# The second layer's last feed-forward by seven-product pairs, with the state-space set-up moved around it

## The chip, the core and the metric

The kernel runs on one core of a Trainium2 chip, in one launch. The metric is device time in microseconds (us), the median of three runs. The engines are TensorE (PE: matmuls; PEld: its weight loads), VectorE (DVE), ScalarE (ACT), GpSimd (POOL) and SyncE (SP, which issues most DMAs). They run side by side and wait for each other through semaphores.

## The reference, cut to what matters

Two transformer blocks follow each other. The first has two layers; each layer is a feed-forward, a mixer (latent attention and a gated recurrence, merged, times `w_out`), and a second feed-forward. The second block takes its result through a state-space branch, a sparse attention branch and one more feed-forward.

```python
def swiglu(x, w_gu, w_down):
    gate, up = jnp.split(x @ w_gu, 2, axis=-1)
    return (jax.nn.silu(gate) * up) @ w_down
...
    for l in range(DEPTH):
        h = h + 0.5 * swiglu(rms_norm(h, ffn1_norm[l]), ffn1_w_gu[l], ffn1_w_down[l])
...
        h = h + merged @ w_out[l]
        h = h + 0.5 * swiglu(rms_norm(h, ffn2_norm[l]), ffn2_w_gu[l], ffn2_w_down[l])
    return rms_norm(h, final_norm)[:, N_META:]
...
    dt = jnp.exp(log_dt.astype(jnp.float32))[:, None]
    mag = jnp.exp(ar * dt)
    abar_r = mag * jnp.cos(ai * dt)
    abar_i = mag * jnp.sin(ai * dt)
    den = ar * ar + ai * ai
    nr = abar_r - 1.0
    coef_r = (nr * ar + abar_i * ai) / den
    coef_i = (abar_i * ar - nr * ai) / den
```

The width is 1024 and the feed-forward's hidden width 2816. There are 528 tokens (16 of them meta tokens, 512 real); from the second layer's `w_out` on only the 512 real ones are kept. Everything is float32.

## The kernel before

**Units.** Every product of a weight matrix with the tokens is cut into units of 128 output channels. A unit has up to 8 tiles of 128x128 weights. SP loads them into one of four `raw` buffers (`load`); ACT copies them to the rounded float32r half `wh` (`hi`, L1286), three units ahead of the one that PE works on (`ahead`, AHEAD = 3); POOL subtracts to get the rest, `wl` (`split`, L581, one instruction, or four of 128x256 where `kp=2`). PE forms three terms per tile: wh with the tokens' high half, wh with their low half, then, at the end of the unit, wl with the high half (`gemm`, L720 for 512 columns, L722 for two times 264). The last term waits for the unit's `split_done`. Two PSUM pairs take the units in turn, so a unit can start once DVE has evacuated the one two before it.

**A residual step.** After `w_out` (`wo` on PE) and after a feed-forward, DVE adds the unit in PSUM to hT (`add_residual`, L1816); ACT squares it and makes the high half xh for the next norm (L1299, L1300), then copies the weights of three units on; DVE adds the squares (L1805) and makes the low half xl (L1806). The next product's first unit waits for xl tile by tile, and its norm is summed on PE after the last (`norm_sum`, L749). `residual_twice` is the same for the end of the first block, with two sums of squares (L1829 to L1839).

**Feed-forwards.** There are five. Four of them use `ffn_w`: the first 4 of the 22 hidden tiles are made plainly; for each of the other 18 a `turn` makes gate and up together as a 2 by 2 block product with 7 half-size products in place of 8 (Strassen's scheme in Winograd's form). A product is 4 weight tiles by half the tokens, three terms each, so a turn has 84 matmuls of 256 columns (L780) where two plain units have 48 of 512. DVE makes the sums of weights (`w_sums`, `w_sums_lo`), of tokens (`w_tokens`, `w_tlo`) and of products. Down units of 4 tiles are put into most turns; the last 8 down units, of 6 tiles (W_TAIL, units from W_END on), follow, the first two of them interleaved. The fifth, the second layer's second feed-forward, uses the plain `ffn`: three segments of 8, 8 and 6 hidden tiles, each followed by its 8 down units.

**The state-space set-up.** The plain feed-forward also carries the discretisation of the second block's state space. DVE works it off in pieces (`discretise`, a generator), one behind some down units of the first two segments (`s5_tables` says which). ACT's exponentials and sines stand there too, and the four DMAs of B and C on ACT's queue. DVE's last piece sets `coef_ok`. POOL's `tables(0)` waits for it and then makes the first of four groups of tables in nine steps, one after each split of the third segment's 12 gate and up units. Each engine runs its instructions in the order written; a wait holds all that stands behind it on that engine.

Of the kernel before, what the change touches and what calls it, by code (L numbers as in the profile page):

```python
# [24 lines left out]
ALU = mybir.AluOpType  # L25
ACT = mybir.ActivationFunctionType
AX = mybir.AxisListType.X
P = 128
# [16 lines left out]
SEGS = (8, 8, 6)  # L45
# [6 lines left out]


FFN_UNITS = 2 * FT + KD * len(SEGS)

# [21 lines left out]
B2 = LAYER + U_F2 + FFN_UNITS  # L77
# [7 lines left out]
FFN_KT = [kt for nf in SEGS for kt in [KD] * (2 * nf) + [nf] * KD]  # L85
MIX_KT = W_KT + [KD] * 6 + [KQ] * 6 + [KKV] * 8 + [KD] * 32 + [4] * 16 + [KD] * 8
KT1 = (MIX_KT + W_KT, MIX_KT + FFN_KT)
KT2 = [KD] * 29 + [4] * 20 + [KD] * 8 + W_KT
assert len(KT1[0]) == LAYER
# [47 lines left out]
def build(nc, a, out):  # L137
    with ExitStack() as ctx:
# [151 lines left out]
        s5c = R[:, 8608:9120].rearrange("p (n g) -> p n g", n=16)  # L290
        Cr, Ci, Dr, Di = (R[:, 9120 + 512 * i:9632 + 512 * i].rearrange("p (g c) -> p g c", g=GRP) for i in range(4))
        Br, Bi = (R[:, 512 * i:512 * i + 512].rearrange("p (g c) -> p g c", g=GRP) for i in range(2))
        ANG, ang_t = R[:, 1024:2176], R[:, 2176:3328]
# [185 lines left out]
        def _(sp):  # L479
# [14 lines left out]
            def ffn(l, ub, gate, up, down, up0):  # L494
                f0, k = 0, ub
                for nf in SEGS:
                    with sp.Fori(0, nf // 2) as i:
                        for j in range(2):
                            f, kj = f0 + j, k + 2 * j
                            load(l, kj, cols(gate, l, 0, KD, f * P + i * (2 * P)), KD, i)  # L500
                            load(l, kj + 1, cols(up, l, 0, KD, up0 + f * P + i * (2 * P)), KD, i)
                    k += 2 * nf
                    with sp.Fori(0, KD // 4) as i:
                        for j in range(4):
                            load(l, k + j, cols(down, l, f0, nf, j * P + i * (4 * P)), nf, i)
                    k += KD
                    f0 += nf

# [29 lines left out]
            for l in range(DEPTH):  # L538
# [16 lines left out]
                (ffn_w, ffn)[l](l, U_F2, a["ffn2_w_gu"], a["ffn2_w_gu"], a["ffn2_w_down"], DFF)  # L555
# [13 lines left out]
        def _(pool):  # L569
# [45 lines left out]
            def ffn(l, ub, beside):  # L615
                k = ub
                for g, nf in enumerate(SEGS):
                    if g == len(SEGS) - 1:
                        for j in range(2 * nf):
                            split(l, k + j, KD)  # L620
                            next(beside, None)
                    else:
                        run(l, k, [KD] * 4, nf // 2)
                    run(l, k + 2 * nf, [nf] * 4, KD // 4)
                    k += 2 * nf + KD
# [44 lines left out]
            ffn(DEPTH - 1, U_F2, tab[0])  # L670
            for _ in tab[0]:
                pass
# [23 lines left out]
            ffn_w(None, U_F3, 3)  # L696
# [5 lines left out]
        def _(pe):  # L702
# [134 lines left out]

            def ffn(l, ub, fi, x0, T, nrm):

                th = T // 2  # L840
                k, f0 = ub, 0
                for g, nf in enumerate(SEGS):
                    peel = 0
                    if g == 0:
                        peel = 1
                        for j in range(4 * peel):
                            gemm(l, k + j, KD, (xh, xl), th,
                                 ready=(lambda kk: (S["x_ready"], x0 + kk + 1)) if j == 0 else None,
                                 sums=((norm_sum, (nrm, T)),) if j == 0 else None)
                    with pe.Fori(0, nf // 2 - peel) as i:  # L850
                        for j in range(4):
                            gemm(l, k + 4 * peel + j, KD, (xh, xl), th, i)
                    k += 2 * nf
                    with pe.Fori(0, KD // 4) as i:
                        for j in range(4):
                            gemm(l, k + j, nf, (ah, al), th, i,
                                 ready=(lambda kk, f0=f0: (S["a_ready"], fi * FT + f0 + kk + 1)) if j == 0 else None)
                    k += KD
                    f0 += nf
# [125 lines left out]
            for l in range(DEPTH):  # L985
# [145 lines left out]
                if l < DEPTH - 1:  # L1131
                    ffn_w(l, U_F2, l * 2 + 1, xb + KD + KQ + KKV, T, xb + 2 * KD + KQ + KKV, 1)
                else:
                    ffn(l, U_F2, l * 2 + 1, xb + KD + KQ + KKV, T, xb + 2 * KD + KQ + KKV)
# [134 lines left out]
            ffn_w(None, U_F3, 2 * DEPTH, x2, SEQ, x2 + KD, 3)  # L1269
# [5 lines left out]
        def _(act):  # L1275
# [12 lines left out]
            def ahead(l, k, i=0, turns=1):  # L1288

                kts = KT2 if l is None else KT1[l] + W_KT[:AHEAD]  # L1290
# [97 lines left out]
            def ffn(l, ub, fi, T, nrm, gain, last, hook):  # L1388
                k, f0 = ub, 0
                for g, nf in enumerate(SEGS):  # L1390
                    def turn(i, turns, k=k, f0=f0):
                        for j in range(2):
# [1281 lines left out]
```

## Time and profile before

| | |
|---|---|
| time, median of 3 runs (lowest to highest) | 3209.92 us (3209.78 to 3214.49) |
| profiled execution: its time, and its span from first to last instruction | 3215.99 us, 3214.2 us |
| granted TensorE clock, mean | 0.994 of full speed |
| busy share of the span: PE, PEld, DVE, ACT, POOL | 97%, 89%, 66%, 38%, 42% |

The profile is one execution. Times in its views are microseconds from the span's start. A timeline row has start, duration, engine, line of the kernel, operation, the names of what is written and read, the shape, the count of instructions merged into it, and in brackets the idle time of the engine before it and what ended that. A window row has the stretch and its length, then busy time and count of PE, PEld, DVE, ACT and POOL, then the granted TensorE clock, the DMA engines' busy share, and GB/s. Matmuls overlap, so a single one's duration is longer than its pace.

### The profile page before, as it was taken

The numbers are of one execution on the slowest core, as the hardware profiler recorded it, in microseconds if no ns is written. First come the engines' busy times: TensorE is split into PE (matmuls) and PEld (weight loads), VectorE is DVE, ScalarE is ACT, GpSimd is POOL, SyncE is SP. The second block draws the span as 40 slices with busy tenths as digits, with TensorE's granted clock in tenths as the row PEclk, the third lists the DMA queues.
The fourth block names the chain that finished last, engine by engine and source line by source line (L and its number), as shares of the span: only waits on it lengthen the run. The fifth ranks groups of instructions, "written<-read, shape, count | busy, mean of one in ns | idle before, by whom it ended". The sixth has DMA issues, their size and how long they took to land.

```text
span 3214.2 us, 56292 instructions
## 1 busy us (share of the span) xinstructions
PE 3124.9 (97%) x21348; PEld 2854.8 (89%) x21348; DVE 2122.7 (66%) x2968; ACT 1214.5 (38%) x1824; POOL 1350.3 (42%) x960
## 2 busy tenths in 40 slices
PE   7999999999999999999999999999999999999999
PEld 7999989999999999999999888788887777788997
DVE  7888652467588886888662467533235678658885
ACT  4344443322344444444343322332324434344442
POOL 3444442233644444444442132644455552344443
PEclk9999999999999999999999999999999999999999
DMA  4333322123333333333322133333333533233333
GB/s 133 93 92 102 93 70 60 50 87 124 99 87 98 99 100 89 94 100 100 88 81 66 47 89 121 99 95 108 94 93 89 112 105 114 66 92 98 102 98 95
DMA packets 545926, 299.03 MB, mean 93 GB/s; under 512 B 24336, under 2 KB 529680, under 8 KB 545616
## 3 DMA queue, kind: packets, MB, share of 16 engines
q1 hardware_dynamic: 515152, 258.78, 28.3%
q10 hardware_dynamic: 30592, 37.73, 3.7%
q8 instruction: 126, 2.06, 0.3%
q14 instruction: 56, 0.46, 0.0%
HBM read 278.37 MB, written 16.91 MB: 92 GB/s over the span
## 4 chain that ended last, share of the span: by engine, by line
PE 59%; issue 22%; POOL 8%; DVE 8%; ACT 1%; DMA 1%; ACTq 1%; POOLq 0%; DVEq 0%; SPq 0%
PE pair L720 21%; PE aux L780 20%; PE pair L722 16%; POOL wl L581 8%; DVE TL L1883 1%; DVE R L1877 1%; DVE tmp L1887 1%; DVE SL L1867 1%; DVE al L1892 1%; DMA raw<-ffn_w_gu 0%; DVE tmp L1792 0%; DMA raw<-w_ffn_gate 0%; ACTq L1670 0%; DVE R L1876 0%; PE aux L749 0%
## 5 line engine op out<-in xcount | busy, mean ns | idle before, releaser
L581 POOL TENSOR_TENSOR wl<-raw,wh 128x256 fp32r<-128x256 f32 (+3 forms) x848 | 1173.0, 1402 | 1834.2 <-ACT wh L1286 1405.0
L1286 ACT ACTIVATE wh<-raw 128x1024 fp32r<-128x1024 f32 (+4 forms) x613 | 511.9, 837 | 482.6 <-DMA raw<-ffn_w_gu 237.5
L722 PE MATMUL pair<-xh,wh 128*128 128x264 f32 x1344 | 233.3, 295 | 24.9 <-DVE xl L1806 14.8
L1816 DVE SCALAR_TENSOR_TENSOR hT<-pair,hT 128x528 f32 (+3 forms) x208 | 144.9, 697 | 168.9 <-PE pair L720 127.3
L722 PE MATMUL pair<-xl,wh 128*128 128x264 f32 x1344 | 220.6, 286 | 0.0
L720 PE MATMUL pair<-xh,wh 128*128 128x512 f32 x776 | 219.9, 405 | 0.1
L722 PE MATMUL pair<-ah,wh 128*128 128x264 f32 x1256 | 211.9, 286 | 8.2 <-DVE al L1892 3.2
L722 PEld LDWEIGHTS pair<-xh,wh 128*128 128x128 f32 x1344 | 188.9, 192 | 32.9 <-issue 12.2
L722 PE MATMUL pair<-xh,wl 128*128 128x264 f32 x1344 | 215.8, 286 | 0.8 <-POOL wl L581 0.8
L720 PE MATMUL pair<-xl,wh 128*128 128x512 f32 x776 | 212.4, 395 | 0.0
L720 PE MATMUL pair<-xh,wl 128*128 128x512 f32 x776 | 209.3, 395 | 0.3 <-POOL wl L581 0.3
L722 PE MATMUL pair<-al,wh 128*128 128x264 f32 x1256 | 208.9, 283 | 0.0
L722 PE MATMUL pair<-ah,wl 128*128 128x264 f32 x1256 | 191.3, 283 | 0.0
L722 PEld LDWEIGHTS pair<-xl,wh 128*128 128x128 f32 x1344 | 187.7, 190 | 0.0
L722 PEld LDWEIGHTS pair<-xh,wl 128*128 128x128 f32 x1344 | 185.1, 190 | 1.2 <-POOL wl L581 1.2
L722 PEld LDWEIGHTS pair<-ah,wh 128*128 128x128 f32 x1256 | 176.1, 188 | 11.1 <-ACT wh L1286 7.0
L1334 ACT ACTIVATE ah<-tmp 128x528 f32 (+3 forms) x110 | 70.7, 643 | 288.1 <-DVE tmp L1887 288.1
L720 PEld LDWEIGHTS pair<-xh,wl 128*128 128x128 f32 x776 | 146.1, 188 | 34.8 <-POOL wl L581 0.7
L720 PEld LDWEIGHTS pair<-xl,wh 128*128 128x128 f32 x776 | 146.7, 189 | 33.2 <-issue 0.2
L720 PEld LDWEIGHTS pair<-xh,wh 128*128 128x128 f32 x776 | 145.0, 190 | 35.1 <-issue 3.8
L722 PEld LDWEIGHTS pair<-al,wh 128*128 128x128 f32 x1256 | 175.3, 188 | 0.0
L722 PEld LDWEIGHTS pair<-ah,wl 128*128 128x128 f32 x1256 | 168.2, 188 | 0.0
(419 smaller groups left out, 6698.2 us busy)
## 6 DMA issues: line engine op xcount, KB each, us to landing
raw<-ffn_w_gu SPq DMA_DIRECT2D x176, 512.0 KB, 3.7
raw<-w_in SPq DMA_DIRECT2D x103, 512.0 KB, 3.8
raw<-ffn_w_down SPq DMA_DIRECT2D x96, 256.0 KB, 2.7
raw<-ffn_w_down SPq DMA_DIRECT2D x32, 384.0 KB, 3.4
raw<-w_out SPq DMA_DIRECT2D x24, 512.0 KB, 3.8
raw<-w_ffn_gate SPq DMA_DIRECT2D x22, 512.0 KB, 4.7
raw<-w_ffn_up SPq DMA_DIRECT2D x22, 512.0 KB, 3.8
gate_scratch<-gst ACTq DMA_DIRECT2D x32, 256.0 KB, 3.0
```

The source lines that it names most:

```text
L581: ins = nc.gpsimd.tensor_tensor(wl[:, k % SPL, n], raw[:, k % SPL, n], wh[:, k % SPL, n].bitcast(F32), ALU.subtract)
L720: return nc.tensor.matmul(pp[:, 0, :], wk, x[:, kk, t0:t0 + SEQ], start=first, stop=last)
L722: mm = nc.tensor.matmul(pp[:, h, 0:th], wk, x[:, kk, t0 + h * th:t0 + (h + 1) * th], start=first, stop=last)
L780: mm = nc.tensor.matmul(aux[:, b, 0:th], u(kk), y(kk), start=t == 0 and kk == 0, stop=t == 2 and kk == 3)
L1286: nc.scalar.activation(wh[:, k % SPL, n0:n], raw[:, k % SPL, n0:n], ACT.Copy).then_inc(S["split_hi"], 1)
L1334: nc.scalar.activation(ah[:, bass.ds(tile, 1), 0:T].rearrange("p o t -> p (o t)"), tm(A32, T), ACT.Copy).then_inc(S["ahi_done"], 1)
L1816: v.scalar_tensor_tensor(halves(hm, T // 2), psum_pair(k, T // 2), factor, halves(hm, T // 2), ALU.mult, ALU.add).then_inc(S["evacuated"], ...
L1867: v.tensor_tensor(SL[:, sl], ws32[x], SH[:, sl].bitcast(F32), ALU.subtract).then_inc(S["w_lo"], 1)
L1877: step(v.scalar_tensor_tensor(t2, b22, own(kk + 4), t1, ALU.mult, ALU.subtract))
L1883: v.tensor_tensor(wtl(th)[:, :, kk, :], wt32(th)[:, :, kk, :], wth(th)[:, :, kk, :].bitcast(F32), ALU.subtract).then_inc(S["w_tlo"], 1)
L1887: v.tensor_tensor(tm(A32, T), tm(SG, T), tm(US, T), ALU.mult).then_inc(S["a_done"], 1)
L1892: v.tensor_tensor(al[:, fsl, 0:T].rearrange("p o t -> p (o t)"), tm(A32, T), ah[:, fsl, 0:T].rearrange("p o t -> p (o t)").bitcast(F32), A ...
```

## The change

The plain `ffn` goes from all five engines, and the second layer's second feed-forward uses `ffn_w` like the others. The set-up moves. Its angles (five DVE pieces, two exponentials and two sines on ACT) go beside the second layer's `w_out` units, in `residual`: a DVE piece after each of the first five units. Its coefficients (six DVE pieces) go beside the eight W_END units, in `residual_twice`, one after each unit's evacuation; the DMAs of B and C go to the start of the same phase, after all products have read the buffers that they overwrite. POOL's nine table steps go after the splits of the last three W_END units (one each) and of the first three input units of the second block (two each).

On POOL:

```diff
-            def ffn_w(l, ub, fs):
+            def ffn_w(l, ub, fs, beside=None):
...
-                run(l, ub + W_END, [W_TAIL] * 4, KD // 4)
+                if beside is None:
+                    run(l, ub + W_END, [W_TAIL] * 4, KD // 4)
+                    return
+                for j in range(KD):
+                    split(l, ub + W_END + j, W_TAIL)
+                    if j >= 5:
+                        next(beside)
...
             tab = [tables(b) for b in range(4)]
-            ffn(DEPTH - 1, U_F2, tab[0])
-            for _ in tab[0]:
-                pass
+            ffn_w(DEPTH - 1, U_F2, 3, tab[0])
...
             for j in range(13):
                 split(None, U_IN2 + j, KD, kp=2)
-                if j >= 3:
-                    more(1, 1)
+                more(int(j >= 3), 1 if j >= 3 else 2)
```

On ACT (`s5_angles` is called before each unit's own work in `residual`):

```diff
+            def s5_angles(m):
+
+                if m == 0:
+                    act.wait_ge(S["s5v_in"], 16)
+                    nc.scalar.activation(s5c[:, 0, :], s5v[:, 2 * GRP:3 * GRP], ACT.Exp).then_inc(S["act_step"], 1)
+                if m == 3:
+                    act.wait_ge(S["s5_pre"], 1)
+                    nc.scalar.activation(MGE[:, :, :], MGE[:, :, :], ACT.Exp).then_inc(S["act_step"], 1)
+                if m == 6:
+                    act.wait_ge(S["s5_pre"], 2)
+                    nc.scalar.activation(ANG, ANG, ACT.Sin, scale=TWO_PI_IN).then_inc(S["act_step"], 1)
+                    nc.scalar.activation(s5c[:, 3:5, :], s5c[:, 3:5, :], ACT.Sin).then_inc(S["act_step"], 1)
...
             def residual_twice(l, ub, nrm, gain, T):
 
+                act.wait_ge(S["w_prod"], W_PAIRS * 4 * 5 + 5)
+                for dst, name in ((Br, "B_re"), (Bi, "B_im"), (Cr, "C_re"), (Ci, "C_im")):
+                    act.dma_start(dst.rearrange("p g c -> p (g c)"), a[name]).then_inc(S["s5_par"], 16)
```

On DVE:

```diff
-            def residual(l, ub, factor, t0, nrm, gain, T):
+            def residual(l, ub, factor, t0, nrm, gain, T, beside=iter(())):
                 for m in range(KD):
                     add_residual(l, ub + m, m, factor, T)
                     prep(t0 + m, hT[:, m, T1 - T:T1], gain(m), xh[:, m, 0:T], xl[:, m, 0:T], T, m == 0)
+                    if m < 5:
+                        next(beside, None)
...
                     add_residual(l, ub + m, m, factor, T)
                     if m >= 1:
                         tile(m - 1)
+                    next(coefficients, None)
                 tile(KD - 1)
...
+            def coefficients_of_steps():
+
+                dve.wait_ge(S["act_step"], 5)
+                step(v.tensor_copy(MG[:, :, :], MGE[:, :, :]))
+                step(v.tensor_copy(th8, th8e))
+                for n in range(4):
+                    step(v.tensor_tensor(PT[:, n], ang4[:, n], MGE[:, :, :], ALU.mult))
+                    if n % 2:
+                        yield
...
+                step(v.reciprocal(den, den))
+                yield
...
+                yield
+                dve.wait_ge(S["s5_par"], 64)
...
+                    if n == 0:
+                        step(ins)
+                        yield
+                ins.then_inc(S["coef_ok"], 1)
```

`angles_of_steps`, the first half of the old `discretise`, has the same instructions as before except that the last reduction to turns is done in two halves. Two copies are new in the coefficients (MG and th8), because the angles now live outside the buffer that the seven-product stage overwrites.

## Rows read from the trace of the kernel before

**Rows 1.** Page, part 1: busy time, share of the span, instructions.

```profile
PE 3124.9 (97%) x21348; PEld 2854.8 (89%) x21348; DVE 2122.7 (66%) x2968; ACT 1214.5 (38%) x1824; POOL 1350.3 (42%) x960
```

**Rows 2.** Windows: plain feed-forward, last one by seven products, first layer's second.

```profile
2082.57:2450.94 368.37, 368.06 (x1590) 298.19 (x1589) 125.97 (x193) 120.95 (x149) 174.10 (x81) 1.00 0.33 97
2852.01:3210.85 358.84, 350.64 (x2237) 313.69 (x2235) 289.14 (x331) 140.47 (x193) 151.38 (x83) 1.00 0.33 98
877.14:1243.45 366.31, 360.89 (x2958) 359.33 (x2957) 299.27 (x345) 150.68 (x208) 157.90 (x85) 1.00 0.33 95
```

**Rows 3.** Timeline of PE, first product of two turns, last feed-forward.

```profile
2916.87 0.64 PE L780 MATMUL aux<-xh,wh 128*128 128x256 f32 x4
...
2932.57 0.74 PE L780 MATMUL aux<-xh,wh 128*128 128x256 f32 x4
```

**Rows 4.** Timeline of DVE beside the second layer's output units.

```profile
2048.30 0.69 DVE L1816 SCALAR_TENSOR_TENSOR hT<-pair,hT 128x512 f32<-128x512 f32 x1 [7.52 <-PE pair L720]
...
2060.53 0.69 DVE L1816 SCALAR_TENSOR_TENSOR hT<-pair,hT 128x512 f32<-128x512 f32 x1 [1.63 <-PE pair L720]
2062.54 0.69 DVE L1805 TENSOR_TENSOR tmp<-tmp 128x512 f32<-128x512 f32 x1 [1.31 <-ACT xh L1300]
2063.15 0.74 DVE L1806 SCALAR_TENSOR_TENSOR xl<-hT,gcur,xh 128x512 fp32r<-128x512 f32 x1
...
2082.77 0.69 DVE L1816 SCALAR_TENSOR_TENSOR hT<-pair,hT 128x512 f32<-128x512 f32 x1 [2.20 <-PE pair L720]
```

**Rows 5.** Timeline of POOL there: the split of the unit three ahead.

```profile
2063.53 3.04 POOL L581 TENSOR_TENSOR wl<-raw,wh 128x256 fp32r<-128x256 f32 x4 [1.94 <-ACT wh L1286]
```

**Rows 6.** Windows: longest and shortest of the five DVE angle pieces.

```profile
2201.03:2204.65 3.62, 3.62 (x18) 2.92 (x17) 3.27 (x11) 0.36 (x1) 1.29 (x1) 1.00 0.48 145
...
2212.08:2215.10 3.02, 3.02 (x15) 2.45 (x14) 2.73 (x9) 0.00 (x0) 1.25 (x1) 1.00 0.59 174
```

**Rows 7.** Timeline of DVE, recurrence: one line beside POOL's splits and alone.

```profile
1938.52 0.95 DVE L2259 TENSOR_TENSOR tmp<-HK,tmp 128x256 f32<-128x256 f32 x1
...
1942.34 0.40 DVE L2259 TENSOR_TENSOR tmp<-HK,tmp 128x256 f32<-128x256 f32 x1
```

**Rows 8.** Timeline of POOL in the same stretch.

```profile
1938.34 3.50 POOL L581 TENSOR_TENSOR wl<-raw,wh 128x256 fp32r<-128x256 f32 x4 [1.66 <-ACT wh L1286]
```

**Rows 9.** Timeline of ACT: the sine of the angles, a table load.

```profile
2333.31 1.15 ACT L1609 ACTIVATE R<-R 128x1152 f32<-128x1152 f32 x1
...
2458.74 1.28 ACT L1305 ACT_TABLE_LOAD   x1
```

**Rows 10.** Timeline of DVE: one unit of the first block's end.

```profile
2438.63 0.69 DVE L1816 SCALAR_TENSOR_TENSOR hT<-pair,hT 128x512 f32<-128x512 f32 x1 [1.33 <-PE pair L720]
2439.24 1.01 DVE L1829 SCALAR_TENSOR_TENSOR xl<-hT,gcur,xh 128x512 fp32r<-128x512 f32 x1
2440.17 1.28 DVE L1839 TENSOR_TENSOR tmp<-tmp 128x512 f32<-128x512 f32 x2
```

**Rows 11.** Windows: the old coefficient pieces.

```profile
2339.94:2342.92 2.98, 2.98 (x15) 2.41 (x14) 2.84 (x5) 0.00 (x0) 1.15 (x1) 1.00 0.60 176
2345.57:2349.16 3.59, 3.59 (x17) 2.89 (x17) 3.07 (x16) 0.00 (x0) 0.00 (x0) 1.00 0.52 148
2351.13:2355.49 4.36, 4.36 (x20) 3.53 (x20) 4.16 (x7) 0.00 (x0) 0.00 (x0) 1.00 0.41 120
```

**Rows 12.** Timeline of POOL: two table steps, the split of a down unit.

```profile
2355.54 1.95 POOL L653 TENSOR_TENSOR con<-R 128x1024 f32<-128x1024 f32 x1 [14.45 <-DVE R L2390]
...
2364.29 2.86 POOL L659 TENSOR_TENSOR con<-con 128x1024 f32<-128x1024 f32 x1
...
2437.86 1.84 POOL L581 TENSOR_TENSOR wl<-raw,wh 128x768 fp32r<-128x768 f32 x1 [2.31 <-ACT wh L1286]
```

**Rows 13.** Windows: PE short of work in the recurrence, and the stretch after.

```profile
743.00:746.40 3.40, 1.37 (x11) 1.10 (x11) 3.15 (x8) 0.00 (x0) 0.00 (x0) 1.00 0.25 73
746.40:749.80 3.40, 3.40 (x17) 3.40 (x18) 0.93 (x2) 1.13 (x2) 0.00 (x0) 0.51 0.00 0
```

More of the change, by code:

```diff
@@ L44 @@
 FT = DFF // P
-SEGS = (8, 8, 6)
 GRP, STATE, PCH = 32, 64, 16
@@ L1386, in ffn_w, with residual @@
                 last(l, ub + W_END, nrm, gain, T)
[L1388 to L1392, printed above, removed]
-                            act.wait_ge(S["evacuated"], U(l, k + 2 * j, i) + 1 + PAIRS)
-                            nc.scalar.activation(tm(SG, T), tm(GS, T), ACT.Silu).then_inc(S["silu_done"], 1)
-                            ahead(l, k + 2 * j, i, turns)
-                            activated(fi * FT + f0 + j + i * 2, j + i * 2, T)
-                            ahead(l, k + 2 * j + 1, i, turns)
-                    peel = nf != KD
-                    with act.Fori(0, nf // 2 - peel) as i:
-                        turn(i, nf // 2 - peel)
-                    if peel:
-                        turn(nf // 2 - 1, 1)
-                    k += 2 * nf
-                    if g == len(SEGS) - 1:
-                        last(l, k, nrm, gain, T)
-                    else:
-                        for m in range(KD):
-                            ahead(l, k + m)
-                            hook(g, m)
-                    k += KD
-                    f0 += nf
-            def residual(l, ub, nrm, gain, T):
+            def s5_angles(m):
[9 more added lines that the diff above has]
+                    nc.scalar.activation(s5c[:, 3:5, :], s5c[:, 3:5, :], ACT.Sin).then_inc(S["act_step"], 1)
+            def residual(l, ub, nrm, gain, T, beside=None):
                 for m in range(KD):
+                    if beside is not None:
+                        beside(m)
                     act.wait_ge(S["evacuated"], U(l, ub + m) + 1 + PAIRS)
@@ L2119, in _, with reduce_angle @@
             inv_rms(0, T1, rstd)
+            n2 = 1 + DEPTH * NORMS
+            X2 = KD + DEPTH * TILES
+            def reduce_angle(x, t):
+                step(v.tensor_scalar(t, x, 1.0 / (2 * np.pi), MAGIC, ALU.mult, ALU.add))
+                step(v.tensor_scalar(t, t, MAGIC, None, ALU.subtract))
+                for part in (TWO_PI_HI, TWO_PI_MID, TWO_PI_LO):
+                    step(v.scalar_tensor_tensor(x, t, -part, x, ALU.mult, ALU.add))
+                return v.tensor_scalar(x, x, PI_IN, -PI_IN, ALU.min, ALU.max)
@@ new lines, in turns @@
+            def turns(y, t):
+                step(v.tensor_scalar(t, y, MAGIC, MAGIC, ALU.add, ALU.subtract))
+                return v.tensor_tensor(y, y, t, ALU.subtract)
+            ar, ai = s5v[:, 0:GRP], s5v[:, GRP:2 * GRP]
+            dt_, art, thr, cth, sth, nr, abi, den, c0_, c1_, cr, ci, th8e, thn = (s5c[:, n, :] for n in range(14))
+            kidx = con[:, C_KIDX:C_KIDX + CH + 1].unsqueeze(1).broadcast_to([P, GRP, CH + 1])
+            ang4 = ANG.rearrange("p (n g k) -> p n g k", n=4, g=GRP)
@@ L2121, in _ @@
+            angles_early, coefficients = angles_of_steps(), coefficients_of_steps()
             for l in range(DEPTH):
@@ new lines, in last @@
+                def last(k):
+                    gain = lambda m: gcur[:, 3 * KD + m:3 * KD + m + 1]
+                    if l < DEPTH - 1:
+                        residual(l, k, 0.5, xb + 2 * KD + KQ + KKV, nb + 4, gain, T)
+                    else:
+                        residual_twice(l, k, 0.5, X2 - KD, gain, SEQ)
+                ffn_w(l, U_F2, l * 2 + 1, T, 0.5, last, 2 * l + 1, lambda m: gcur[:, 2 * KD + m:2 * KD + m + 1])
+            assert next(coefficients, None) is None
+            th = SEQ // 2
```

248 lines of the change are left out of this document (61 added, 187 removed).

## The prediction

> **What bounds the kernel now.** The page's first part comes first: PE is busy in 97% of the span, every other engine in at most 66% [rows 1]. So a change is worth what it takes from PE's stream, less what it makes PE wait. The second view is a window over the feed-forward that changes, beside one over the last feed-forward, which has the same width, the same 512 tokens and the seven products already [rows 2]. The plain one takes 368.37 us with 0.31 idle (368.37 - 368.06); its 1590 matmuls go at 0.2315 us each. The seven-product one takes 358.84 us, and PE is idle in 8.20 of them. DVE is busy 289 us there against 126: what the reader is to see is that the changed stage leaves DVE little room, and that whatever rode along in the plain stage must go elsewhere. The places it goes to are read in timelines of DVE, ACT and POOL.
>
> **The products: what is removed.** A turn is the distance of its first product to the next turn's, 15.70 us [rows 3]. In it stand 24 matmuls of 512 columns for two down units (5.56 us at 0.2315), so the 84 products take 10.14. Two plain units take 48 x 0.2315 = 11.11. Eighteen turns save 18 x 0.97 = 17.5 us, and 7.9 more idle time than now (8.20 - 0.31) leaves 9.6; the two windows themselves differ by 9.53. I take **-9.5**. Should the new stage be idle only as much as the first layer's second feed-forward (366.31 - 360.89 = 5.42), it is -12.3 [rows 2]. The token sums, weight sums, splits and DMAs of the seven products are inside the window that I copy, so they cost nothing extra; their cover is the same PE stream, and where it is too thin stand the 8.20 us.
>
> **Angles beside the output units.** Here PE gives DVE a unit every 24 x 0.2315 = 5.56 us. DVE's own round is 3.36 (2060.53 to 2063.89), of which 1.31 is waiting for ACT [rows 4]. So 2.2 us are free, and a piece comes into five rounds. In their old places the five pieces took 3.02 to 3.62 with 1.25 to 1.29 of POOL's split beside them [rows 6], so about 2.1 on their own: 5.46 per round, and it would just fit. But POOL's split starts 3.0 us after the unit's evacuation [rows 4, 5], 0.4 before the piece does, and here it is four instructions, 3.04 in all. DVE and POOL then take turns: the same DVE line needs 0.95 us beside splits of this shape and 0.40 alone, and POOL's four take 3.50 [rows 7, 8]. Call w the wait per piece. DVE comes to unit 5 at 2048.30 + 5 x (5.46 + w) and to unit 7 two rounds later, at 2082.3 + 5w, where it now is at 2082.77 [rows 4]. ACT's sines stand before unit 6: a table load and a sine, 1.28 + 1.15 [rows 9], begun when ACT is through with unit 5 (3.0 after its evacuation starts), end 5.5 to 5.6 after it, while unit 6 is evacuated 4.05 after it; that adds 1.5. The first exponential is under the wait for unit 0 and the second is short; neither enters. PE hides 1.3: today the last xl is there at 2086.1 and PE comes to the norm's sum 21 matmuls (4.86) after 2082.57. The loss is 5w - 0.3. If just one DVE instruction waits for one small split, w is 0.4 and the loss 1.7; if the short instructions wait for all four (0.88 - 0.2 each), w is 2.7 and the loss 13.2. Rows 7 are the nearest: four waits of 0.55 are 2.2, less a little for pieces of fewer instructions. With w = 2.0 I take **+9.7**.
>
> The Trainium skill, GPSIMD Engine Reference, section 1, says that GpSimd's SBUF interfaces are shared with VectorE, which contends when it has two SBUF inputs or runs in a two-port mode. The trace agrees (0.95 against 0.40). By the rule alone, every instruction of the pieces contends, w is 2.7 and the whole sum +18.3 in place of the +14.8 below.
>
> **Coefficients beside the last down units.** These units have 18 matmuls, 4.17 us. Count from T, the end of unit 0. Unit 1 ends with it, unit 2 starts when unit 0 is evacuated and ends at T + 5.2, unit 5 at T + 17.7. Unit 6 would run from 17.7 to 21.9 and needs its wl after 12 matmuls, at T + 20.5. POOL's split of unit 6 is written behind the first table step, and that step behind the wait for `coef_ok`, which DVE's sixth piece sets behind the evacuation of unit 5. So the step, 1.95, and the split, 1.84 [rows 12], begin only at `coef_ok`. It cannot come before 17.7 + 0.69 + 2.3 (the low half and sums of a tile [rows 10]) + 2.2 (half of 4.36 [rows 11]) = T + 22.9; then the split ends at 26.7 and PE waits 6.2. But DVE is the slower: six evacuations 4.1, five tiles 11, and pieces of 1.8 (2.98 less the 1.15 of POOL), 0.5 for the two new copies (an estimate by their columns against these products), 3.6 and 4.4 [rows 11], 25.4 in all without a gap. The split then ends at 29.2 and PE waits 8.7. POOL's splits of units 3 to 5, in one instruction of 1.84 each, fall into this; a wait of 1.25 at each, as in rows 6, makes it 12.5, and 1.84 at each 14.2. I take **+12**, bounds 6.2 and 15. What is queued behind POOL's wait is the splits of units 6 and 7 and of the second block's input units, and for them PE waits. DVE has nothing behind it that PE needs earlier; ACT's four DMAs are issued under the interleaved first two units and land long before the fifth piece.
>
> **Tables.** With PE held at unit 6, unit 7's split comes 3.8 us later (step and split) and is needed at 4.2: covered. Then a step of 2.86 [rows 12] and the split of the first input unit, four instructions of 3.04 [rows 5], end 9.7 us after unit 6's split, and PE needs it after 6 + 18 + 14 matmuls, 8.8: **+0.9**, bounds 0 and 1.6. The second and third input unit's splits with two steps each are under PE's 5.56 us per unit and the norm's chain. POOL's steps left out of the old third segment give nothing back; they were hidden.
>
> **The clock.** Where PE did only 1.37 us of work in 3.40, the next 3.40 ran at half the clock, 1.2 GHz in place of 2.4 [rows 13]. A wait of some 12 us should do that; 3.4 us at half cost **+1.7**, bounds 0 and 3.4.
>
> **Sum.** -9.5 + 9.7 + 12 + 1.7 + 0.9 = +14.8. On the profiled execution's own 3215.99 that is 3230.8; this execution is 6.1 above the median of the runs, 3209.92, which becomes **3224.7**. The ends: -12.3 + 1.7 + 6.2 = -4.4, or 3205.5; and -9.5 + 13.2 + 15 + 3.4 + 1.6 = +23.7, or 3233.6. What this kernel's runs can tell from no change is about 0.2%, 6.4 us.
>
> **Rivals.**
> *No change to be seen.* DVE and POOL hardly meet (w = 0.4) and the coefficients come between their floor and DVE's unhindered time: -9.5 + 1.7 + 6.2 to 8.7 + 1.7 + 0.9, that is +1.0 to +3.5, some 3212. For it: rows 6 show one wait per piece, not four. Against it: rows 7 and 8.
> *Faster.* POOL never comes late to unit 6: `coef_ok` is set by T + 16.7 (20.5 - 3.8). Then -9.5 + 1.7 + 0.9 = -6.9, 3203.0. Against it: by the order of the code it stands behind unit 5's evacuation, 22.9 at the earliest, so two units' durations or the order would have to be other than I read them.
> *Slower still, by the clock.* Beside the output units PE would work 5.56 of every 7.5 us. If the clock falls there too, as behind the thin stretch of rows 13, a unit takes 11.1, and some five units lose 3.6 each, 18 more: 3243. Against it: 74% is far more work than the 40% of that row.
> The Trainium skill, TensorE: Matmul & The Clock Gate, Part 1, has the clock fall to half when PE idles; by that rule the long wait at unit 6 costs and the short ones here do not, and rows 13 agree.
>
> **How the numbers follow.** Both stalls, 3216.5 to 3234: 0.60. No change to be seen: 0.20. Faster: 0.10. By the clock: 0.10. So faster 0.10, same 0.20, slower 0.70. The likeliest gives 3224.7. From 3207 to 3234 the first two cases and little else are held, 8 in 10.
>
> **What would show it.** In the changed profile the feed-forward's turns should stand 15.7 us apart and its idle time, the end left out, be 5 to 8 us. PE should wait once for some 12 us before a wl term of the seventh down unit, ended by POOL, with POOL idle before a table step that ends on DVE's Di. In the output units PE should wait 1 to 3 us per unit for hT's evacuation, with angle pieces of 3.5 to 5 us. I am wrong if that long wait is missing, if the pieces beside the output units stay near 2.1, or if the turns are slower than 15.7.

## The result, and the profile after

The changed kernel takes 3223.78 us, the median of seven runs (3219.91 to 3228.58); the kernel before, run beside it, 3213.6 (3209.78 to 3214.49). The ratio is 1.0034, with a 95% interval from 1.0024 to 1.0044: 0.34% or 11 us slower, where +14.8 and 3224.7 were forecast. The profiled execution took 3228.58 us, with a span of 3226.5.

The page's first part of the changed kernel answers to [rows 1]. PE is busy 10.5 us less, and DVE 205 us more:

```profile
PE 3114.4 (97%) x21996; PEld 2873.6 (89%) x21996; DVE 2327.3 (72%) x3188; ACT 1251.6 (39%) x1897; POOL 1347.5 (42%) x976
```

For the stage itself one stretch is cut out of each kernel: from the first product of the second layer's third output unit, where all of them still do the same, to a small matmul behind the second block's fourth input unit, where they do so again. Windows of the kernel before: the stretch, then its first and last part (the middle one, the feed-forward, is in [rows 2]).

```profile
2049.13:2477.06 427.93, 427.47 (x1845) 346.30 (x1846) 155.80 (x226) 146.91 (x183) 214.46 (x124) 1.00 0.33 97
2049.13:2082.57 33.44, 33.44 (x144) 27.13 (x145) 14.15 (x20) 15.28 (x21) 21.36 (x22) 1.00 0.38 110
2450.94:2477.06 26.12, 25.98 (x114) 20.98 (x113) 15.68 (x13) 10.68 (x13) 19.00 (x23) 1.00 0.28 81
```

Windows of the changed kernel: the stretch, the output units, the feed-forward up to its third W_END unit, the rest of it, and the input units.

```profile
2049.63:2491.94 442.31, 414.10 (x2492) 362.43 (x2493) 364.88 (x446) 183.30 (x254) 208.01 (x136) 0.99 0.32 94
2049.63:2091.34 41.71, 34.66 (x144) 26.76 (x145) 30.33 (x55) 16.93 (x24) 18.97 (x21) 1.00 0.31 89
2091.34:2425.70 334.36, 326.06 (x2129) 293.70 (x2128) 286.32 (x328) 137.34 (x191) 144.60 (x78) 1.00 0.34 98
2425.70:2463.49 37.79, 27.02 (x109) 21.11 (x109) 30.00 (x50) 18.35 (x28) 16.63 (x9) 0.86 0.29 84
2463.49:2491.94 28.45, 26.36 (x113) 20.86 (x112) 18.23 (x15) 10.67 (x13) 27.82 (x29) 1.00 0.26 74
```

The stretch is 14.38 us longer. The output units give 41.71 - 33.44 = +8.27. Six W_END units of 18 matmuls at 0.2315 us are 25.0 us, and take 37.79: +12.8. The rest of the feed-forward is 334.36 + 25.0 against 368.37: -9.0. The input units give +2.33. In the rest of the kernel, where the code is the same, this execution is 2.1 us shorter than that of before; nothing below rests on that part.

The waits of PE stand in its timeline (rows with a wait), first at the output units, then from the third W_END unit on:

```profile
2049.63 2.10 PE L694 MATMUL pair<-mh,wh 128*128 128x512 f32 x8 [0.19 <-DVE hT L1738]
2056.48 2.09 PE L694 MATMUL pair<-mh,wh 128*128 128x512 f32 x8 [1.03 <-DVE hT L1738]
2064.07 2.09 PE L694 MATMUL pair<-mh,wh 128*128 128x512 f32 x8 [1.79 <-DVE hT L1738]
...
2085.70 2.10 PE L694 MATMUL pair<-mh,wh 128*128 128x512 f32 x8 [1.70 <-DVE hT L1738]
...
2439.89 1.64 PE L694 MATMUL pair<-ah,wh 128*128 128x512 f32 x6 [1.44 <-DVE hT L1738]
2456.52 2.93 PE L694 MATMUL pair<-ah,wl 128*128 128x512 f32 x6 [9.33 <-POOL wl L563]
...
2471.00 3.72 PE L732 MATMUL aux<-tmp,con 128*128 128x256 f32 x16 [1.81 <-DVE xl L1753]
```

Five waits of 1.0 to 1.8 us end on hT's evacuation, and one of 9.33 us, before the seventh W_END unit's last term, on POOL. What keeps DVE is in its timeline beside the third output unit, to be held against [rows 4]:

```profile
2065.84 0.74 DVE L1728 SCALAR_TENSOR_TENSOR xl<-hT,gcur,xh 128x512 fp32r<-128x512 f32 x1
2066.50 0.72 DVE L2062 TENSOR_SCALAR ybuf<-ybuf 128x32 f32<-128x32 f32 x1
2067.25 0.66 DVE L2063 COPY ybuf<-ybuf 128x32 f32<-128x32 f32 x1
2067.95 0.68 DVE L2029 TENSOR_SCALAR ybuf<-ybuf 128x64 f32<-128x64 f32 x1
2068.66 0.66 DVE L2030 TENSOR_SCALAR ybuf<-ybuf 128x64 f32<-128x64 f32 x1
2069.36 0.74 DVE L2032 SCALAR_TENSOR_TENSOR ybuf<-ybuf 128x64 f32<-128x64 f32 x3
2070.14 0.19 DVE L2033 TENSOR_SCALAR ybuf<-ybuf 128x64 f32<-128x64 f32 x1
2070.36 0.69 DVE L1738 SCALAR_TENSOR_TENSOR hT<-pair,hT 128x512 f32<-128x512 f32 x1
```

POOL's four small splits run beside them, in POOL's timeline:

```profile
2066.23 3.04 POOL L563 TENSOR_TENSOR wl<-raw,wh 128x256 fp32r<-128x256 f32 x4 [4.54 <-ACT wh L1234]
```

Four instructions of 32 and 64 columns take 0.66 to 0.72 us beside the splits, and one of the same kind 0.19 when they are over, at 2069.27. And POOL itself, at the long wait:

```profile
2436.52 1.85 POOL L563 TENSOR_TENSOR wl<-raw,wh 128x768 fp32r<-128x768 f32 x1 [3.75 <-ACT wh L1234]
2452.66 1.93 POOL L629 TENSOR_TENSOR con<-R 128x1024 f32<-128x1024 f32 x1 [14.29 <-DVE R L2101]
2454.66 1.80 POOL L563 TENSOR_TENSOR wl<-raw,wh 128x768 fp32r<-128x768 f32 x1
```

It waits 14.29 us for DVE's last coefficient, makes the table step, and then the split that PE waits for.

### The profile page after: what moved, and what is told of

The parts are those of the page before. It is cut to its first block, busy times and chain, and to the rows that moved or that the text cites. A ratio compares the mean times of both kernels' runs of the same rounds, so it can differ in the third digit from the quotient of the medians.

```text
span 3226.5 us, 58142 instructions
## 1 busy us (share of the span) xinstructions
PE 3114.4 (97%) x21996; PEld 2873.6 (89%) x21996; DVE 2327.3 (72%) x3188; ACT 1251.6 (39%) x1897; POOL 1347.5 (42%) x976
## 4 chain that ended last, share of the span: by engine, by line
PE 56%; issue 22%; DVE 10%; POOL 8%; ACT 2%; DMA 1%; ACTq 1%; POOLq 0%; DVEq 0%; SPq 0%
PE aux L754 25%; PE pair L696 16%; PE pair L694 12%; POOL wl L563 8%; DVE R L1802 1%; DVE TL L1808 1%; DVE tmp L1812 1%; DVE SL L1792 1%; DMA raw<-ffn_w_gu 1%; DVE al L1817 1%; DVE tmp L1714 1%; DVE hT L1738 1%; DVE tmp L1844 0%; DVE R L1801 0%; DVE tmp L1841 0%
## 5 line engine op out<-in xcount | busy, mean ns | idle before, releaser
L563 POOL TENSOR_TENSOR wl<-raw,wh 128x256 fp32r<-128x256 f32 (+3 forms) x846 | 1140.3, 1368 | 1849.3 <-ACT wh L1234 1319.8
L696 PEld LDWEIGHTS pair<-xh,wh 128*128 128x128 f32 x1344 | 188.1, 191 | 32.5 <-issue 12.2
L1792 DVE TENSOR_TENSOR SL<-negt,SH 128x1024 fp32r<-128x1024 f32 x90 | 197.6, 2195 | 0.0
L696 PEld LDWEIGHTS pair<-xl,wh 128*128 128x128 f32 x1344 | 187.5, 190 | 0.0
L696 PEld LDWEIGHTS pair<-xh,wl 128*128 128x128 f32 x1344 | 185.0, 190 | 1.4 <-POOL wl L563 1.4
L754 PE MATMUL aux<-TH,SH 128*128 128x264 f32 (+1 forms) x1080 | 174.8, 284 | 2.6 <-DVE tmp L1833 2.6
L754 PE MATMUL aux<-TL,SH 128*128 128x264 f32 (+1 forms) x1080 | 174.3, 284 | 0.0
L754 PE MATMUL aux<-TH,SL 128*128 128x264 f32 (+1 forms) x1080 | 173.6, 283 | 0.0
L694 PE MATMUL pair<-ah,wh 128*128 128x512 f32 x464 | 154.6, 401 | 5.9 <-DVE al L1817 2.2
L754 PEld LDWEIGHTS aux<-TH,SH 128*128 128x128 f32 x1080 | 151.1, 189 | 6.7 <-DVE tmp L1833 3.6
```

What stands on the lines that cost most here:

```text
L563: ins = nc.gpsimd.tensor_tensor(wl[:, k % SPL, n], raw[:, k % SPL, n], wh[:, k % SPL, n].bitcast(F32), ALU.subtract)
L694: return nc.tensor.matmul(pp[:, 0, :], wk, x[:, kk, t0:t0 + SEQ], start=first, stop=last)
L696: mm = nc.tensor.matmul(pp[:, h, 0:th], wk, x[:, kk, t0 + h * th:t0 + (h + 1) * th], start=first, stop=last)
L754: mm = nc.tensor.matmul(aux[:, b, 0:th], u(kk), y(kk), start=t == 0 and kk == 0, stop=t == 2 and kk == 3)
L1792: v.tensor_tensor(SL[:, sl], ws32[x], SH[:, sl].bitcast(F32), ALU.subtract).then_inc(S["w_lo"], 1)
```

## The experiments

The stretch of each kernel, in its own profiled execution, beside the ratio of its runs to those of the kernel before:

| kernel | stretch, us | against before | feed-forward in it | input units in it | PE idle in it | ratio of the runs (95% interval) |
|---|---|---|---|---|---|---|
| before | 427.93 | | 368.37 | 26.12 | 0.46 | |
| changed | 442.31 | +14.38 | 372.15 | 28.45 | 28.21 | 1.0034 (1.0024 to 1.0044) |
| e1_gap | 433.10 | +5.17 | 371.77 | 27.87 | 20.65 | 1.0020 (1.0008 to 1.0032) |
| e2_order | 441.41 | +13.48 | 365.03 | 34.66 | 23.39 | 1.0047 (1.0030 to 1.0063) |
| e3_both | 431.31 | +3.38 | 364.86 | 33.02 | 18.91 | 1.0013 (1.0004 to 1.0022) |
| e5_none | 424.47 | -3.46 | 359.76 | 31.26 | 12.89 | 0.9990 (0.9981 to 0.9999) |
| e4_late | 426.85 | -1.08 | 362.80 | 30.60 | 14.78 | 0.9992 (0.9982 to 1.0003) |
| e4_spread | 425.19 | -2.74 | 363.03 | 28.70 | 13.90 | 0.9995 (0.9984 to 1.0005) |
| e6_onesplit | 444.09 | +16.16 | 372.60 | 28.00 | 29.79 | one run, 3238.05 us |
| e7_best | 421.34 | -6.59 | 361.22 | 26.66 | 11.27 | 0.9976 (0.9966 to 0.9986) |
| e8_none_late | 419.84 | -8.09 | 359.88 | 26.51 | 9.11 | 0.9970 (0.9959 to 0.9981) |

The feed-forward's column ends at the first product of the second block's first input unit, and the next column goes from there to the end of the stretch. What is left of a stretch are the output units: 33.44 us before, 41.7 in the changed kernel and in e2_order, 43.5 in e6_onesplit, 33.4 to 33.5 in all others.

Single runs of one kernel lie up to 0.7% apart, so the stretch tells small steps better than the ratio. Each stretch is that of one execution, though, and the granted clock in it can differ between executions (see e2_order).

**e1_gap: the angle piece earlier in DVE's round.**

```diff
                     add_residual(l, ub + m, m, factor, T)
-                    prep(t0 + m, hT[:, m, T1 - T:T1], gain(m), xh[:, m, 0:T], xl[:, m, 0:T], T, m == 0)
                     if m < 5:
                         next(beside, None)
+                    prep(t0 + m, hT[:, m, T1 - T:T1], gain(m), xh[:, m, 0:T], xl[:, m, 0:T], T, m == 0)
```

> The angle piece is moved ahead of the unit's sum of squares and low half on DVE, into the time in which DVE waits 1.31 us for ACT and before POOL's split begins (3.0 us after the evacuation). Nothing else is changed. Theory: the pieces are long because short DVE instructions wait for POOL's split beside them. Then they shrink from 3.3 to 4.2 us to about 2.1, DVE's round to about 4.2 us, under PE's 5.56, and the gaps of PE at the output units (8.25 us in all up to the next product) go but for the sine: about 3215.5 us, 8 less than the changed kernel, still some 2 above before. Rival: the pieces are long by themselves. Then they stay above 3 us, only the 1.31 us of waiting are won per unit, and about 1 to 2 us of PE's gaps stay: 3217 us. The lengths of the pieces decide. The long wait at the seventh W_END unit stays in both, 9 to 10 us.

The stretch is 9.2 us shorter than the changed kernel's, and PE's waits at the output units are gone, also the one that the sine was to leave. The runs' median, 3218.07 us, lies above both forecasts; the lengths of the pieces decide, as was set down. The same piece as above, in DVE's timeline of this kernel:

```profile
2057.74 0.17 DVE L2062 TENSOR_SCALAR ybuf<-ybuf 128x32 f32<-128x32 f32 x1
2057.95 0.18 DVE L2063 COPY ybuf<-ybuf 128x32 f32<-128x32 f32 x1
...
2059.40 0.20 DVE L2033 TENSOR_SCALAR ybuf<-ybuf 128x64 f32<-128x64 f32 x1
```

1.86 us, where it took 3.83: the piece is long only beside POOL. The second piece still meets a split (5.66 us) and PE doesn't wait for it, because the idle time of the round is used now.

**e2_order: POOL's table steps behind all W_END splits.**

```diff
                 for j in range(KD):
                     split(l, ub + W_END + j, W_TAIL)
-                    if j >= 5:
-                        next(beside)
...
-                more(int(j >= 3), 1 if j >= 3 else 2)
+                more(int(j >= 4), (3, 2, 2, 2)[j] if j < 4 else 1)
```

> POOL's nine table steps all go behind the W_END splits: 3, 2, 2 and 2 after the splits of the first four input units of the second block, and the second group's nine one unit later than now. Nothing else is changed. Theory: PE's long wait is for the split that stands behind the wait for coef_ok. Then the 9.33 us and the 1.3 us at half the clock behind it go, and at most 2 come back where DVE, still behind with the coefficients, hands out the last low halves late: 3213 to 3215 us, 9 to 11 less than the changed kernel. Rival: DVE is the bound of that stretch, and POOL's wait only stands in front of it. Then PE waits for hT or xl instead, at the first input unit, and no more than 5 us are won: 3219 us or more.

My theory fell, and the rival held as to the time. The wait of 9.33 us is gone, and the stretch is only 0.9 us shorter. PE's waits of this kernel, in the same place:

```profile
2441.81 1.63 PE L692 MATMUL pair<-ah,wh 128*128 128x512 f32 x6 [1.44 <-DVE hT L1736]
2447.62 1.63 PE L692 MATMUL pair<-ah,wh 128*128 128x512 f32 x6 [1.40 <-DVE hT L1736]
2453.78 1.64 PE L692 MATMUL pair<-ah,wh 128*128 128x512 f32 x6 [1.75 <-DVE hT L1736]
...
2465.68 0.80 PE L692 MATMUL pair<-xh,wh 128*128 128x512 f32 x1 [4.00 <-DVE xl L1751]
2470.73 5.35 PE L730 MATMUL aux<-tmp,con 128*128 128x256 f32 x16 [0.84 <-DVE xl L1751]
```

In the place of the long wait stand others, all but one of 0.47 us ended by DVE. The columns of the table show that two things cancel here. The feed-forward is 372.15 - 365.03 = 7.1 us shorter: so much POOL's order did cost there. The input units are 34.66 - 28.45 = 6.2 us longer, for the edit puts the table steps beside DVE's last sums (e5_none and e8_none_late price that place). e3_both against e1_gap, the same edit, has -6.9 and +5.2. The waits of 1.4 to 1.8 us for hT that stay at the W_END units are DVE's queue.

PE is idle 4.8 us less and busy 3.9 us more: the mean granted clock of the stretch is 0.98, where the changed kernel has 0.99. Behind the wait of 4.00 us the 16 norm matmuls take 5.35 us in place of 3.72. The clock also falls at the output units, behind a wait of 1.79 us, though their code is the changed kernel's, where it is 1.00. Windows of e2_order there, whose clocks are means over a part at 2.4 GHz and a part at 1.2:

```profile
2065.50:2068.90 3.40, 2.52 (x9) 2.10 (x10) 2.09 (x5) 2.53 (x4) 0.36 (x1) 0.85 0.56 154
2068.90:2072.30 3.40, 3.40 (x11) 2.66 (x11) 3.19 (x8) 0.00 (x0) 2.67 (x4) 0.65 0.00 0
```

The output units take 41.72 us all the same, for a wait of 1.33 us is gone. Why the runs of e2_order lie above those of the changed kernel, whose stretch is longer, the stretch doesn't show; the intervals overlap.

**e3_both: both edits.**

> Both edits, of the angle pieces and of the table steps. Theory: the two losses stand in different places and add up: 3204 to 3207 us, 0.2 to 0.3% below before. Rival: with both gone a third wait takes their place (the last low halves beside the tables, or the sine ahead of the seventh output unit), and the time stays at 3210 us or more, which is no change against before.

The rival held: +3.38 us and a ratio of 1.0013. The waits at the W_END and input units are those of e2_order within 0.5 us, and yet the 16 norm matmuls take 3.72 us here, where they took 5.35 there.

**e5_none: the products by themselves.** The pieces on DVE become eight fills with zeros (the expectation says seven); the set-up's computation is left out. Both edits of order are in. The angles, cut to their core:

```diff
-                step(v.tensor_tensor(art, ar, dt_, ALU.mult))
...
+                v.memset(MGE[:, :, :], 0.0).then_inc(S["s5_pre"], 1)
                 yield
...
+                step(v.memset(s5c[:, 3:5, :], 0.0))
+                v.memset(ANG, 0.0).then_inc(S["s5_pre"], 1)
```

> Leaves out the set-up's computation: the angle and coefficient pieces on DVE are replaced by seven fills with zeros; exponentials, sines, DMAs, POOL's tables and all else stay, and both edits of order are in. So it prices the products by themselves. Theory: about 9 us less than before by the sum (9.5 in the prediction, 9.0 as the trace of the changed kernel gives it): 3204 to 3205 us. If the run with both edits and the whole set-up gives the same, the set-up is hidden there; if this one is much lower than 3203, the set-up costs elsewhere in a place that the theory doesn't name; if it is at 3208 or more, the seven products are worth less here than the sum took.

0.9990 is less of a gain than the products should give. The waits at the W_END units are gone, and the feed-forward is 364.86 - 359.76 = 5.1 us shorter than with both edits: that is what the coefficients in DVE's queue cost there. But one wait stays, for the last low half; after it the 16 norm matmuls take 5.16 us in place of 3.72:

```profile
2448.94 5.16 PE L730 MATMUL aux<-tmp,con 128*128 128x256 f32 x16 [3.85 <-DVE xl L1751]
```

There POOL makes its first three table steps, one behind the other, and DVE's last pair of sums takes 5.18 us beside them, where [rows 10] have 1.28. That pair, in DVE's timeline, then the second and third step, in POOL's:

```profile
2442.57 5.18 DVE L1761 TENSOR_TENSOR tmp<-tmp 128x512 f32<-128x512 f32 x2
...
2442.17 2.28 POOL L630 TENSOR_TENSOR con<-R 128x1024 f32<-128x1024 f32 x1
2444.53 2.67 POOL L633 TENSOR_TENSOR con<-con 128x1024 f32<-128x1024 f32 x1
```

**e4_late and e4_spread: less in DVE's queue at the W_END units.** In their expectations the W_END units are counted from zero.

```diff
-                    next(coefficients, None)
+                    if m < 4:
+                        next(coefficients, None)
                 tile(KD - 1)
+                for _ in coefficients:
+                    pass
...
-                more(int(j >= 4), (3, 2, 2, 2)[j] if j < 4 else 1)
+                more(int(j >= 6), (0, 0, 3, 2, 2, 2, 2, 2, 1, 1, 1, 1, 1)[j])
```

> On top of both edits of order: the last two coefficient pieces (six products of 512 columns) go from the W_END units to behind the last low half, where DVE waits for PE's norm sums (3.87 us); POOL's table steps start two input units later (3, 2, 2, 2 after the third to sixth input unit's split, then the second group's nine by the thirteenth). Theory: what holds PE at the W_END units is DVE's queue, so less in the queue is less waiting: the waits at the seventh and eighth unit, and the two of 4.0 and 1.3 us for the last low halves, where POOL's tables run beside DVE, go; the 1.4 to 1.5 us at the fifth and at most 1.4 at the sixth stay. That is 6 to 8 us less than with both edits alone: 3205 to 3208 us against 3212.8 of before in the last runs. Rival: the late low halves come from ACT or from PE's own order and not from DVE's load; then the 4.0 us stay, and the time is 3211 us or more.

The waits of 1.75 and 4.0 us went, and 1.44 and 1.39 stayed, as expected. A new one came in: six products behind the last low half take 6.5 us beside POOL's splits, the norm is late, and PE waits 2.1 us for an input unit's evacuation. The stretch is 4.5 us shorter than with both edits, where 6 to 8 were forecast. Two things were changed at once, DVE's pieces and the tables' place: the feed-forward gains 2.1 us and the input units 2.4.

e4_spread moves seven instructions besides, behind the angles, and so ahead of `prep` in the sixth and eighth output unit:

```diff
-                    if m < 5:
-                        next(beside, None)
+                    next(beside, None)
...
-                    if m < 4:
+                    if m < 3:
                         next(coefficients, None)
...
+                yield
+                step(v.tensor_tensor(c0_, ar, ar, ALU.mult))
...
+                step(v.reciprocal(den, den))
+                yield
+                yield
+                dve.wait_ge(S["act_step"], 5)
+                step(v.tensor_tensor(nr, mag1, cth, ALU.mult))
...
+                step(v.tensor_tensor(abi, mag1, sth, ALU.mult))
```

> Further: the seven small instructions for the denominator and the first terms of the coefficients go from the W_END units to the sixth and eighth output units (behind the evacuation, ahead of the low half), so that three pieces stay beside the W_END units. Theory: the waits at the fifth and sixth W_END unit go to 1 us or less, and the output units take nothing for it, since DVE waits there 1.31 us per unit: 3203 to 3207 us, faster than before by 0.2 to 0.3%. Rival: the small instructions meet POOL's splits in their new place and hold the last low half of the output units, and what is won at W_END is lost there: no better than the kernel without this step.

At the W_END units 2.83 us of waiting became 1.31, but the rival held at the output units: PE waits 1.94 us for the last low half there. In DVE's timeline of e4_spread one small instruction and that low half are long, beside two splits of 2.63 and 2.84 us:

```profile
2081.56 1.81 DVE L2080 TENSOR_TENSOR ybuf<-R,ybuf 128x32 f32<-128x32 f32 x1
...
2083.87 0.69 DVE L1725 TENSOR_TENSOR tmp<-tmp 128x512 f32<-128x512 f32 x1
2084.48 2.86 DVE L1726 SCALAR_TENSOR_TENSOR xl<-hT,gcur,xh 128x512 fp32r<-128x512 f32 x1
```

The stretch is 1.7 us shorter than e4_late's, and the ratio no better.

**e6_onesplit: the changed kernel, POOL's splits of the output units in one instruction.**

```diff
-                run(l, U_WO, [KD] * 4, 2, 2)
+                run(l, U_WO, [KD] * 4, 2, 2 if l < DEPTH - 1 else None)
```

> The changed kernel with POOL's split of each of the second layer's output units in one instruction of 128x1024 in place of four of 128x256; nothing else is changed. Theory: a DVE instruction that meets a POOL instruction waits for that one's end, and one DVE instruction passes between two of POOL's. Then a piece waits once for nearly the whole 2.6 us of the split in place of about four times 0.5: one instruction of each of the first pieces takes 1.9 to 2.5 us, the others 0.18, and the pieces take 4.0 to 4.6 us where they now take 3.2 to 4.2; PE's gaps at the output units are the same or up to 4 us larger in all. Rival: the two engines slow each other in proportion to what they do at the same time. Then no instruction stands out, and the pieces stay as long as now.

As expected. The first instructions of the third piece, in DVE's timeline:

```profile
2071.26 2.38 DVE L2062 TENSOR_SCALAR ybuf<-ybuf 128x32 f32<-128x32 f32 x1
2073.68 0.18 DVE L2063 COPY ybuf<-ybuf 128x32 f32<-128x32 f32 x1
```

The split beside it, in POOL's timeline:

```profile
2070.98 2.63 POOL L563 TENSOR_TENSOR wl<-raw,wh 128x1024 fp32r<-128x1024 f32 x1 [5.20 <-ACT wh L1234]
```

One instruction of 32 columns ends with POOL's; the next take 0.18. The piece is 4.07 us long, 0.2 more than beside four splits. The stretch is 1.8 us longer; the rest of this single run's time lies outside it and is not explained.

**e7_best: the small instructions into the turns.** Four groups of them stand in the turns, where DVE waits for the next turn's weights; `scalars` holds them for the second layer's last feed-forward. Here too the expectation counts the W_END units from zero.

```diff
                 v.tensor_tensor(u2_c11, aux[:, 1:3, 0:th], twice(p1), ALU.add).then_inc(S["w_read"], 1)
+                next(beside, None)
                 if following is not None:
                     w_sums(l, following, n + 1, i)
...
-                    if m < 4:
+                    if m in (0, 1, 3):
                         next(coefficients, None)
```

> On top of the kernel with the late pieces: the fifteen small instructions of the coefficients go into four turns of the feed-forward, to the place where DVE waits 1.2 to 1.6 us for the next turn's weights; beside the W_END units stand the four products of the tables' factors (first and second unit) and Dr (fourth); only Di is left behind the last low half. Theory: DVE's queue at the W_END units is what holds PE; with some 6 us less in it, the waits of 1.4 us at the fifth and sixth unit go to 0.5 us or less together, the one of 2.1 us for the first input unit's evacuation goes too, and the turns take nothing. With the products at 8.6 us less and 1 to 2 us of waits left, that is 6 to 8 us under before, a ratio of 0.9975 to 0.998. Rival: the small instructions in the turns push the chain from PE's products over DVE to the next turn, as the waits of 1.3 to 1.5 us in the last turns show that chain near its limit; then new waits of about 1 us in each of four turns take it back: 0.999 or more.

The theory held for the time: a stretch 6.59 us shorter than before, a ratio of 0.9976. The small instructions take 0.17 to 0.35 us each in the turns, and the feed-forward up to its third W_END unit takes 334.39 us, as in the changed kernel (334.36). Of the waits from the third W_END unit on, in PE's timeline, three are left, the middle one at the seventh unit, where Dr's instructions stand beside POOL's splits; 0.5 us or less was forecast for it and the unit before it together:

```profile
2414.64 1.64 PE L692 MATMUL pair<-ah,wh 128*128 128x512 f32 x6 [0.18 <-DVE hT L1736]
2433.06 1.62 PE L692 MATMUL pair<-ah,wh 128*128 128x512 f32 x6 [1.51 <-DVE hT L1736]
2447.16 3.07 PE L730 MATMUL aux<-tmp,con 128*128 128x256 f32 x13 [0.68 <-DVE xl L1751]
```

**e8_none_late: the products by themselves, with the tables later.** The set-up's computation is left out, as in e5_none, and POOL's steps stand as in e4_late:

```diff
-                more(int(j >= 4), (3, 2, 2, 2)[j] if j < 4 else 1)
+                more(int(j >= 6), (0, 0, 3, 2, 2, 2, 2, 2, 1, 1, 1, 1, 1)[j])
```

> Leaves out the set-up's computation (seven fills with zeros in place of the angle and coefficient pieces, as before), with POOL's table steps two input units later. So it prices the products without the wait of 3.85 us for the last low half that the first such kernel had, where POOL's tables ran beside DVE's last sums. Theory: that wait was POOL against DVE; it falls to 1 us or less, and the time to 0.9975 of before, which is the 8.6 us that the matmuls give. Rival: the last low half is late in any case, since the seven-product feed-forward's end keeps DVE busy; then 3 us or more of it stay, and the ratio stays at 0.999.

The theory held: the wait for the last low half falls from 3.85 to 0.56 us, the stretch is 8.09 us shorter than before, and the ratio 0.9970. The row of PE that answers to e5_none's:

```profile
2446.68 3.72 PE L730 MATMUL aux<-tmp,con 128*128 128x256 f32 x16 [0.56 <-DVE xl L1751]
```

The tables' place is the only difference to e5_none. It is worth 424.47 - 419.84 = 4.6 us, all of it in the input units (31.26 and 26.51).

## Why the prediction came out right, point by point

**The products** (-9.5 forecast). The changed kernel's turns stand 15.65 us apart (15.70 forecast, [rows 3]), and its own share is -9.0. In e8_none_late PE is busy 427.47 - 410.73 = 16.7 us less (17.5 forecast) and idle 9.11 - 0.46 = 8.7 us more (7.9): -8.1.

**The angles** (+9.7). +8.27. The pieces take 3.7 to 4.3 us, so the wait w is 1.9 in the mean (2.0 forecast). By the rule of the Trainium skill alone (GPSIMD Engine Reference, section 1) it was 2.7; the trace agrees that DVE and POOL contend, and shows that the instructions that come after the last split don't wait. The sine holds ACT 1.44 us (1.5). That POOL makes the pieces long, and not their own work, e1_gap shows. The prediction had the 1.31 us in which DVE waits for ACT just before the piece, and counted them as lost; POOL is idle then, and e1_gap puts the piece there.

**The coefficients and the clock** (+12 and +1.7). Together +12.8. `coef_ok` came 27.8 us after unit 0's end, between the forecast 25.4 without POOL's splits and 29.2 with three waits of 1.25 us for them. The wait of 9.33 us has 1.44 ahead of it, and what follows runs at half the clock, 1.2 GHz, as in [rows 13]; windows from the wait's second half on:

```profile
2452.50:2456.50 4.00, 0.00 (x0) 0.00 (x0) 0.08 (x1) 0.00 (x0) 3.77 (x3) 0.50 0.00 0
2456.50:2459.90 3.40, 3.38 (x9) 2.72 (x10) 0.42 (x1) 0.00 (x0) 3.32 (x2) 0.58 0.00 0
2459.90:2463.30 3.40, 3.40 (x17) 2.73 (x16) 3.40 (x3) 2.81 (x4) 3.32 (x3) 1.00 0.52 154
```

Six matmuls took 2.72 us in place of 1.39: 1.33 lost. The table of the experiments splits nearly all of the +12.8 in two. POOL's order costs 7.1 us in the feed-forward (e2_order), 6.9 where the output units are free of waits (e3_both against e1_gap); the coefficients in DVE's queue cost 5.1 more (e3_both against e5_none). So the story of splits held behind POOL's wait was right for some 7 of the 12.8. One sentence of it was wrong: "DVE has nothing behind it that PE needs earlier". With the table steps moved, PE waits 1.44, 1.40 and 1.75 us for evacuations that stand behind the pieces. The sum came out because it took the time from DVE's queue ("DVE is the slower"), which sets `coef_ok` as well. What is left open: no run has all six pieces at the W_END units and the tables late.

**The tables** (+0.9). The mis-sized term: the input units give +2.33. POOL's splits there were in time, as forecast; the late thing is DVE's last low half. Its sums, in DVE's timeline of the changed kernel, stand beside splits and the table steps that the wait had pushed there; one of these steps, in POOL's timeline, is the last row:

```profile
2460.75 4.05 DVE L1763 TENSOR_TENSOR tmp<-tmp 128x512 f32<-128x512 f32 x2
...
2466.58 2.80 DVE L1763 TENSOR_TENSOR tmp<-tmp 128x512 f32<-128x512 f32 x2
...
2460.22 2.87 POOL L635 TENSOR_TENSOR con<-con 128x1024 f32<-128x1024 f32 x1
```

POOL was counted for what it delivers, and not for what it takes from DVE; e8_none_late, with the same splits and later tables, has 0.56 us there, e5_none 3.85.

**The sum.** +14.8 forecast, +14.38 in the stretch, some 11 in the runs. The terms were off by 0.5 to 1.4 us each, with both signs. That the median lies within 1 us of 3224.7 is luck besides: the forecast starts from 3209.92, and the kernel before took 3213.6 beside the changed one. The rival "faster" needed `coef_ok` at T + 16.7, which was out of reach. The rival of a slow clock at the output units fell for the changed kernel: the granted clock is 1.00 there. In e2_order, where these units have the same code, it is 0.85 and 0.65 in two windows, and they take no longer for it. So the forecast that the short waits cost no clock held in one execution and not in the other, and the rival's price, 3.6 us a unit, held in neither. What the change could give is -8.1 by e8_none_late, and e7_best keeps 6.6 of it.

## What to carry to other kernels

When a wait ends on an engine that had itself waited, move the step and read the time of each stage, not only the total: here 7.1 us were won in one stage and 6.2 lost in the next, where the moved steps stood beside DVE's last sums. Work that rides along costs by the time of its round: the same piece cost 1.9 us in front of POOL's split and 3.8 beside it. If a stage turns DVE from idle to full, look for DVE's waits inside the new stage (here 1.2 to 1.6 us per turn for weights) and put the riders there.

## What the runs showed of the hardware

In these rows a DVE instruction that reads no PSUM and meets a running POOL instruction does its work only when that one ends, however small it is: 2.38 us for 32 columns beside a POOL instruction of 2.63, 0.72 beside one of about 0.76, 0.17 alone. A larger one ends later by its own work: the low half of 512 columns in e4_spread, 0.74 to 0.75 alone, takes 2.86 and ends 0.55 us after the split that it met. An evacuation, which reads PSUM, isn't held: in the changed kernel one of an input unit takes 0.69 us from 2485.41 on, under a table step that runs from 2484.59 to 2486.54. Cutting POOL's work in four made it little cheaper, since four DVE instructions then wait, one for each. The third piece lost 3.83 - 1.86 = 1.97 us beside 3.04 us of split in four parts, and 4.07 - 1.86 = 2.21 beside 2.63 in one.

A short wait of PE can cost clock or not: behind the same wait of 1.79 us at the output units the granted clock is 1.00 in the changed kernel and 0.85 and then 0.65 in e2_order.
